# A hybrid decoder trunk on eight cores: the order of the first loads and of the first projections is changed

## What was changed

The vectors of the recurrent gates (lambda and two biases) come in an array of their own, 48 KB, into scratch that is free then; the 416 KB of all vectors move to SyncE's queue, between the rows of the first and of the second tile. GpSimd waits for the gates' vectors before it asks for any weights, and asks for the first W1 block in four parts of two input chunks each. TensorE takes tile 0's sums, then tile 0's projections input chunk by input chunk (four PSUM groups open side by side, each chunk as soon as it is scaled), then the same for tile 1. The rows of group 1 are asked for after chunk 2's projections, those of group 2 after the third gate product of unit 0's MLP.

```diff
--- before.py
+++ after.py
@@ -47,6 +47,7 @@
 
     xT = din("xT", [D, NTOK])
     vecs_d = din("vecs", [128, L, NV])
+    gv_d = din("gv", [128, 3, L, DC])
     gfin_d = din("gfin", [128, DC])
     sta_d = din("sta", [L, 128, DC, 2, NS])
     stb_d = din("stb", [L, 128, DC, 3, NS])
@@ -107,6 +108,8 @@
         psa = st.enter_context(nc.psum_tensor("psa", [128, 8, 512], F32))
         tmpv = [W[0][:, 32 * i:32 * i + 32].rearrange("p (l c) -> p l c", l=L) for i in range(6)]
         ua, xc, Mb, rsn, rs2 = W[2], W[3], W[5], W[6], W[4]
+
+        gv = W[3][:, 0:3 * L * DC].rearrange("p (k l c) -> p k l c", k=3, l=L)
         gC = W[1]
 
         X3f = X[3][:].rearrange("p c n -> p (c n)").bitcast(F32)
@@ -138,7 +141,8 @@
             return W[4 + h][:].bitcast(BF16)[:, 0:4 * w].rearrange("p (c n) -> p c n", c=4)
 
 
-        d_vec, d_gf, d_rg = sem("d_vec"), sem("d_gf"), sem("d_rg")
+        d_vec, d_gv, d_gf, d_rg = sem("d_vec"), sem("d_gv"), sem("d_gf"), sem("d_rg")
+        d_wp = [sem(f"d_wp{i}") for i in range(4)]
         d_x0 = [sem(f"d_x0{i}") for i in range(4)]
         d_xg = [sem("d_xg1"), sem("d_xg2")]
         d_w1 = [sem("d_w1a"), sem("d_w1b")]
@@ -207,7 +211,8 @@
 
         def w1_at(U, c):
             q = (c + U) % 2
-            return wmem[:, q * HALF:q * HALF + OFF6], d_w1[q], 16 * (4 * U + c // 2 + 1)
+
+            return wmem[:, q * HALF:q * HALF + OFF6], d_w1[q], 16 * (4 * U + c // 2 + q)
 
         W6_COUNT = {}
         for U in range(1, NU):
@@ -269,12 +274,7 @@
                 hn, ya, yb, mixed = (X[(U + j) % 4] for j in range(4))
                 xd0 = 8 * (U - 1)
                 if U == 0:
-                    for lt in range(2):
-                        t.wait_ge(a_sq0, 2 * lt + 2)
-                        sums(lt, sqn(0, w) if lt == 0 else v4(SIGA[0], w), sqn(1, w) if lt == 0 else v4(SIGB[0], w),
-                             w, p_s0)
                     t.wait_ge(g_hn, 1)
-                    t.wait_ge(v_h1, 8)
                 else:
                     wp = width(units[U - 1][1])
                     t.wait_ge(v_h1, N16 + 16)
@@ -283,18 +283,26 @@
                 def front(c):
                     i = N8 + c
                     buf, d, n = w1_at(U, c)
-                    t.wait_ge(d, n)
+                    if U > 0 or c > 0:
+                        t.wait_ge(d, n)
                     Wc = buf.rearrange("p (kc s j) -> p kc s j", kc=DC, s=5)
                     ws = lambda s: [Wc[:, k, s, :] for k in range(DC)]
                     if U == 0 and c == 0:
 
                         for lt in range(2):
-                            if lt == 1:
-                                t.wait_ge(v_h1, 16)
-                            one(0 + lt, ws(3), hn, lt, w, p_xr if lt else None, 4)
-                            one(2 + lt, ws(1), hn, lt, w, p_gc if lt else None)
-                            one(4 + lt, ws(2), hn, lt, w, p_ha if lt else None)
-                            one(6 + lt, ws(4), hn, lt, w, p_gr if lt else None)
+                            t.wait_ge(a_sq0, 2 * lt + 2)
+                            sums(lt, sqn(0, w) if lt == 0 else v4(SIGA[0], w),
+                                 sqn(1, w) if lt == 0 else v4(SIGB[0], w), w, p_s0)
+                            for k in range(DC):
+                                if lt == 0 and k % 2 == 0:
+                                    t.wait_ge(d_wp[k // 2], 16)
+                                t.wait_ge(v_h1, 8 * lt + k + 1)
+                                for p, s, halo, done in ((0, 3, 4, p_xr), (1, 1, 0, p_gc), (2, 2, 0, p_ha), (3, 4, 0, p_gr)):
+                                    c0 = HALO + lt * w - halo
+                                    ins = t.matmul(psa[:, 2 * p + lt, 0:w + halo], Wc[:, k, s, :],
+                                                   hn[:, k, c0:c0 + w + halo], start=(k == 0), stop=(k == DC - 1))
+                                    if lt == 1 and k == DC - 1:
+                                        ins.then_inc(done, 1)
                     else:
                         if U == 0:
                             t.wait_ge(v_cx, 3 * i)
@@ -561,7 +569,7 @@
                 a.wait_ge(ln_sem, n)
                 a.activation(out, out, AF.Exp, scale=-0.5).then_inc(rs_sem, 1)
 
-            a.dma_start(out=vecs[:], in_=vecs_d).then_inc(d_vec, 16)
+            a.dma_start(out=gv, in_=gv_d).then_inc(d_gv, 16)
             table("natural_log_exp_and_others")
             a.wait_ge(v_pre, 1)
             a.activation(tmpv[1], tmpv[0], AF.Abs).then_inc(a_pre, 1)
@@ -833,9 +841,8 @@
                 ins.then_inc(v_pre, 1)
                 v.wait_ge(v_pre, step)
 
-            v.wait_ge(d_vec, 16)
-            lam_v = vecs[:, :, V_LAM:V_LAM + DC]
-            chain(v.tensor_scalar(tmpv[0], lam_v, -1.0, None, ALU.mult))
+            v.wait_ge(d_gv, 16)
+            chain(v.tensor_scalar(tmpv[0], gv[:, 0], -1.0, None, ALU.mult))
             v.wait_ge(a_pre, 2)
             tu, tu2, tp = tmpv[3], tmpv[4], tmpv[5]
             chain(v.tensor_scalar(tu, tmpv[1], 2.0, None, ALU.add))
@@ -850,8 +857,8 @@
             chain(v.tensor_scalar(tmpv[2], tmpv[0], 0.0, None, ALU.max))
             chain(v.tensor_tensor(tmpv[2], tmpv[2], tmpv[1], ALU.add))
             v.tensor_scalar(sc05[:], tmpv[2], -4.0, None, ALU.mult).then_inc(v_tab, 1)
-            v.tensor_scalar(hba[:], vecs[:, :, V_RBA:V_RBA + DC], 0.5, None, ALU.mult).then_inc(v_tab, 1)
-            v.tensor_scalar(hbx[:], vecs[:, :, V_RBX:V_RBX + DC], 0.5, None, ALU.mult).then_inc(v_tab, 1)
+            v.tensor_scalar(hba[:], gv[:, 1], 0.5, None, ALU.mult).then_inc(v_tab, 1)
+            v.tensor_scalar(hbx[:], gv[:, 2], 0.5, None, ALU.mult).then_inc(v_tab, 1)
 
 
             def scale1(dst, g, lt, c, gain, done):
@@ -883,6 +890,7 @@
                 v.tensor_tensor(x_sb[:, o, c0:c1], psa[:, 6 + lt, 0:c1 - c0], x_sb[:, o, c0:c1],
                                 ALU.add).then_inc(v_xd if lt else v_xh, 1)
 
+            v.wait_ge(d_vec, 16)
             for lt in range(2):
                 v.wait_ge(a_rs0, lt + 1)
                 for c in range(DC):
@@ -1164,8 +1172,12 @@
                         chain(ins)
                 ins.then_inc(g_pre, 1)
 
-            load_w1(0, 0)
             g_.memset(X[0][:, :, 0:HALO], 0.0).then_inc(g_hn, 1)
+
+            g_.wait_ge(d_gv, 16)
+            for i in range(4):
+                g_.dma_start(out=wmem[:, 1280 * i:1280 * i + 1280],
+                             in_=W1r[0, 0, :, 1280 * i:1280 * i + 1280]).then_inc(d_wp[i], 16)
             g_.dma_start(out=rgw[:], in_=rgw_d[0]).then_inc(d_rg, 16)
             load_w1(0, 1)
             for U, (l, g) in enumerate(units):
@@ -1312,10 +1324,13 @@
                 for h in range(2):
                     s.dma_start(out=x_sb[:, 4 * h:4 * h + 4, c0:c1],
                                 in_=xT_v[:, 4 * h:4 * h + 4, c0:c1]).then_inc(d_x0[2 * lt + h], 16)
+                if lt == 0:
+                    s.dma_start(out=vecs[:], in_=vecs_d).then_inc(d_vec, 16)
             s.dma_start(out=gfin[:], in_=gfin_d).then_inc(d_gf, 16)
-            s.wait_ge(v_h1, 16)
+
             for g in (1, 2):
                 c0, c1 = base(g), base(g) + 2 * width(g)
+                s.wait_ge(p_gb if g == 1 else p_g, 3)
                 s.dma_start(out=x_sb[:, :, c0:c1], in_=xT_v[:, :, c0:c1]).then_inc(d_xg[g - 1], 16)
 
             def state(l):
@@ -1416,6 +1431,7 @@
         vec[:, l, V_LAM:V_LAM + 8] = _fm(np.asarray(rg_lambda)[l], 8)
         vec[:, l, V_FCW:V_FCW + 66] = _fm(np.asarray(ffn_conv_w)[l], 22).reshape(128, 66)
         vec[:, l, V_FCB:V_FCB + 22] = _fm(np.asarray(ffn_conv_b)[l], 22)
+    gv = np.ascontiguousarray(np.stack([vec[:, :, v:v + 8] for v in (V_LAM, V_RBA, V_RBX)], axis=1))
     gfin = _fm(np.asarray(norm_final), 8)
     rgw = np.zeros((L, 128, 2, 8, 128), f32)
     for wi, W in enumerate((np.asarray(rg_w_a), np.asarray(rg_w_x))):
@@ -1442,7 +1458,7 @@
     W5r = W5r.reshape(L, FC // 2, 128, DC * 2 * 256)
     wd_ = np.asarray(ffn_w_down, f32).reshape(L, FC, 128, DC, 128)
     W6r = np.ascontiguousarray(wd_.transpose(0, 3, 2, 1, 4)).reshape(L, DC, 128, FC * 128)
-    weights = {"W1r": W1r, "W2r": W2r, "W3r": W3r, "W5r": W5r, "W6r": W6r, "vecs": vec, "gfin": gfin, "rgw": rgw}
+    weights = {"W1r": W1r, "W2r": W2r, "W3r": W3r, "W5r": W5r, "W6r": W6r, "vecs": vec, "gv": gv, "gfin": gfin, "rgw": rgw}
     sca = np.asarray(state_conv_a, f32)
     scb = np.asarray(state_conv_b, f32)
     srg = np.asarray(state_rglru, f32)
```

## What the kernel has to compute

```python
hn = _rmsnorm(x, norm_mix)
proj = hn @ w_in                                  # (B,T,D_IN): gB, gC, ha, xr, gr, merge
conv_a, nbuf_a = _causal_dwconv(gC * ha, buf_a, conv_a_w)
y_a = (gB * conv_a) @ w_a_out
xc, nbuf_b = _causal_dwconv(xr, buf_b, conv_b_w)
xc = xc + conv_b_b
# in _rg_lru: r = sigmoid(xc @ w_a + b_a); i = sigmoid(xc @ w_x + b_x)
log_a = -RG_C * r * jax.nn.softplus(-lam)         # lam = rg_lambda, a vector per layer
y_b = (jax.nn.gelu(gr, approximate=True) * hs) @ w_b_out
x = x + (sigmoid(gate_a) * y_a + sigmoid(gate_b) * y_b) @ w_o
x = x + (silu(causal_dwconv(hf @ ffn_w_up)) * (hf @ ffn_w_gate)) @ ffn_w_down
```

## The kernel as it stood

| what | value |
|---|---|
| time, median of 3 runs (lowest to highest) | 4649.17 us (4362.89 to 5205.0) |
| the profiled execution: its time, its span | 4363.12 us, 4360.6 us |
| busy share of the span: TensorE, VectorE, ScalarE, GpSimd | 98%, 57%, 45%, 9% |
| granted TensorE clock over the span | 0.997 to 0.998 on all cores |
| TensorE busy in 0 to 30 us, 30 to 40, 40 to 50 | 0, 3.16, 9.83 us |
| TensorE busy in 50 to 60, 60 to 70, 70 to 80, 80 to 90 us | 9.44, 8.54, 8.81, 8.54 us |
| DMA in 0 to 10, 10 to 20, 20 to 30 us | 165, 175, 192 GB/s; busy share 0.81, 1.01, 0.97 |
| DMA in 50 to 60, 60 to 70, 70 to 80 us | 293, 197, 280 GB/s; busy share 1.00, 0.99, 1.01 |
| rows of unit 0, four loads | 696 KB each, 30.5 us to landing (median) |
| rows of groups 1 and 2, two loads | 2768 KB each, issued at 47.66 us |

### Profiler output for the unedited kernel

One profiled execution on the slowest core, in us unless ns is written; L12 is line 12 of the kernel. 1 busy time (PEld: TensorE's weight loads), 2 busy tenths in 40 slices (PEclk: granted clock), 3 DMA queues, 4 the chain that ended last, 5 costly groups with the idle time before them and its releaser, 6 DMA issues.

```text
span 4360.6 us, 75151 instructions; the slowest of 8 cores (4355.9 to 4361.3 us)
## 1 busy us (share of the span) xinstructions
PE 4265.4 (98%) x28848; PEld 2793.4 (64%) x28848; DVE 2493.7 (57%) x3162; ACT 1957.4 (45%) x2298; POOL 405.8 (9%) x900
## 2 busy tenths in 40 slices
PE   5999999999999999999999999999999999999997
PEld 3666666666666666666666666666666666666665
DVE  4556546637636645654663663664565466366463
ACT  4535534623633543453463363354355246336432
POOL 1100001100000000110000010111000001011100
PEclk9999999999999999999999999999999999999999
DMA  7665666565655656566655565556665555556566
GB/s 164 114 113 98 115 112 110 106 115 109 121 109 102 114 108 114 106 113 113 124 108 109 103 119 104 107 107 119 113 125 105 111 108 107 105 105 119 106 114 133
DMA packets 84159, 491.14 MB, mean 113 GB/s; under 512 B 12320, under 2 KB 23584, under 8 KB 39072
## 3 DMA queue, kind: packets, MB, share of 16 engines
q0 software_dynamic: 64512, 461.40, 58.0%
q1 hardware_dynamic: 19152, 24.51, 2.2%
q10 hardware_dynamic: 144, 0.43, 0.0%
HBM read 937.46 MB, written 12.97 MB: 218 GB/s over the span
## 4 chain that ended last, share of the span: by engine, by line
PE 89%; DVE 4%; ACT 3%; issue 2%; DMA 1%; DVEq 0%; ACTq 0%; POOL 0%; SPq 0%; POOLq 0%
PE psa L244 89%; DVE w L905 2%; ACT L557 1%; DVE w L959 1%; DMA x_sb<-xT 1%; ACT w L671 1%; ACT w L661 0%; DVE w L952 0%; DMA wmem<-W1r 0%; DVE x_sb L883 0%; DMA wmem<-W2r 0%; DVE x_sb L866 0%; ACT w L644 0%; DVE X L1016 0%; ACT w L577 0%
## 5 line engine op out<-in xcount | busy, mean ns | idle before, releaser
L244 PE MATMUL psa<-X,wmem 128*128 128x346 bf16 (+3 forms) x23808 | 3541.5, 310 | 20.7 <-DVE w L910 6.2
L244 PEld LDWEIGHTS psa<-X,wmem 128*128 128x128 bf16 x23808 | 2301.0, 97 | 1238.1 <-issue 37.4
L244 PE MATMUL psa<-zz,wmem 128*128 128x346 bf16 (+1 forms) x4224 | 641.4, 311 | 0.0
L244 PEld LDWEIGHTS psa<-zz,wmem 128*128 128x128 bf16 x4224 | 413.3, 98 | 209.2
L781 ACT ACTIVATE w<-w 128x692 f32<-128x692 f32 (+1 forms) x264 | 206.2, 781 | 617.4 <-DVE w L1055 387.3
L557 ACT ACT_TABLE_LOAD x326 | 418.3, 1283 | 7.2 <-PEq L40 1.5
L995 DVE TENSOR_TENSOR w<-w,psa 128x692 f32<-128x692 f32 (+1 forms) x96 | 84.2, 877 | 494.8 <-PE psa L244 494.8
L1052 DVE SCALAR_TENSOR_TENSOR w<-psa,vecs_sb,w 128x692 f32<-128x692 f32 (+1 forms) x264 | 247.9, 939 | 176.6 <-ACT w L794 175.8
L1042 DVE TENSOR_TENSOR zz<-w,psa 128x692 bf16<-128x692 f32 (+1 forms) x264 | 231.5, 877 | 185.7 <-ACT w L781 183.8
L794 ACT ACTIVATE w<-psa,vecs_sb 128x692 f32<-128x692 f32 (+1 forms) x264 | 245.4, 929 | 162.5 <-PE psa L244 160.1
L905 DVE SCALAR_TENSOR_TENSOR w<-psa,vecs_sb,w 128x692 f32<-128x692 f32 (+1 forms) x288 | 269.8, 937 | 49.8 <-ACT w L603 28.9
(11 more groups left out here) (106 smaller groups left out, 2329.7 us busy)
## 6 DMA issues: line engine op xcount, KB each, us to landing
wmem<-W5r POOLq DMA_DIRECT2D x132, 1024.0 KB, 8.9
wmem<-W1r POOLq DMA_DIRECT2D x96, 1280.0 KB, 11.3
wmem<-W2r POOLq DMA_DIRECT2D x96, 1024.0 KB, 8.7
wmem<-W6r POOLq DMA_DIRECT2D x96, 704.0 KB, 8.8
wmem<-W3r POOLq DMA_DIRECT2D x24, 1024.0 KB, 8.6
x_sb<-xT SPq DMA_DIRECT2D x2, 2768.0 KB, 30.7
yT<-x_sb SPq DMA_DIRECT2D x4, 1384.0 KB, 10.3
x_sb<-xT SPq DMA_DIRECT2D x4, 696.0 KB, 31.0
```

Source lines behind the costliest of these rows:

```text
L244: ins = t.matmul(psa[:, bank, 0:n], ws[k], xs[k], start=(start and k == 0), stop=(stop and k == len(ws) - 1))
```

## Forecast, written ahead of the run

TensorE was taken as the bound, 98% busy over the span after 55 us. An earlier start (7 us) plus moved row loads (1 us) gave 8 us off 4363.1, hence 4355 us, range 4340 to 4365.

## Timing with the edit

New time over old: 1.0055, so slower.

| | kernel before | changed kernel |
|---|---|---|
| executions that count, first comparison | 4361.52 to 4364.27 us | 4386.36 and 4387.21 us |
| ratio, 95% interval | | 1.0055 [1.0031, 1.0079] |
| the same two kernels in a second comparison | 4361.47 to 4364.23 us (17) | 4363.46, 4365.53, 4366.84, 4381.68 us |
| ratio, 95% interval | | 1.0016 [1.0001, 1.003] |

A median over all executions of the first comparison (4363.58 before, 4791.19 after) mixes in ones in which a whole die ran at a lower clock (mean 0.82 in the longest of the changed kernel, 5164.63 us); the ratios leave those out. The change made the kernel slower by 0.2 to 0.6%, where 8 us less were forecast, and the first measurement lies outside the range of 4340 to 4365 us.

A forecast was written before the change was run, and what follows sets the result against it.

The forecast's parts named there:

- The first tile's rows earlier: Start of the kernel: first rows at about 18 us instead of 31.4, first tile's sums and projections some 12 us earlier.
- The second tile's rows "near 32 us as before": Start of unit 0: the second tile's rows still need the whole 6.4 MB to pass, so land near 32 us.
- 32 matmuls in about 5 us: Second tile's projections on TensorE: 32 matmuls take about 5 us, ending near 43 us instead of about 52.6.
- The expected 6 us at the first tap: ScalarE's first tap, after the projections: starts near 43 us instead of 49.17, only 6 us earlier.
- The chain behind it: Chunks 0 and 1: ScalarE's first tap and the VectorE chain behind it set the pace; gain taken as 7 us.
- The row loads moved "give back at most 2.9 us and cost part of it": Rows of units 1 and 2 moved later: at most 2.9 us of W1 waits saved, part lost again, 1 us net.
- The forecast's way to a slower end: Vectors reach VectorE last and moved row loads delay weight blocks by a few us each: about 4372 us.

## Afterwards

### Why the prediction was wrong

**The main cause.** Two parts of the change were taken for gains, and neither was. The beginning was rebuilt around the rows of the first tile, but the first unit can go on only with both tiles, and the rows of the second arrived no earlier than before, at 35.3 us in both kernels and not at the 32 us of the forecast: blocks of weights that were not needed yet shared the DMA engines with them. With those weights held back until the rows were in, the kernel took 4350.7 us, 11.8 us less than before. Moving the later row loads merely moved a collision with the weights of the projections (W1), from several short waits to one of 4 to 4.5 us. With the beginning alone (row loads in their old place) the kernel took 1.0002 [0.9992, 1.0013] of the time before; with only the row loads moved, 1.0015 [0.9997, 1.0032]; both together, in a repeat, 1.0016 [1.0001, 1.003]. The last two ratios each include one execution with long cores; without it the medians are 4365.5 us in both, against 4362.5 before and 4363.5 with the beginning alone. The measured 1.0055 of the first comparison has 24 us more on top, from a stretch of 163 us at a granted clock of 0.81 on four of eight cores.

**The first tile's rows earlier: right in kind, too small in size.** Forecast at about 18 us instead of 31.4; measured 10.8 us. Its projections ran from 16.9 us, where some 12 us of lead over 41.6 had been forecast. It bought nothing, because TensorE then stood still for 12 us until the second tile's squares.

**The second tile's rows "near 32 us as before": this step failed.** The 31.45 us in the timeline of before was the second half of the *first* tile; the second tile's rows came later, hidden behind the sums and the root of the first. In the kernel before ScalarE squares them without a wait, as soon as that root is formed, so the timeline does not tell when they landed:

```profile
36.58 2.60 ACT L577 ACTIVATE w<-x_sb 128x1392 bf16<-128x1392 f32 x2
```

What shows it is the small vector that SyncE asks for right behind them. The DMA issues of the kernel before and of the changed one, up to 45 us (KB each, us to landing):

```profile
gfin_sb<-gfin SPq DMA_DIRECT2D x1, 4.0 KB, 31.1
```

The line is the same word for word in both. It is issued at 4.24 and 4.28 us, so that queue is empty at 35.3 us in both kernels. The order of loads changed who comes first, and not when the last row lands: 6.4 MB have to pass at about 200 GB/s either way. That is 3.3 of the 5 us by which the end of the second tile's projections missed its forecast. The mechanism is in the DMA queues, 12 to 18 us on core 2 of the kernel before and then 24 to 30 us of the changed one (q0 weights, q1 rows; packets, MB, share):

```profile
q0 software_dynamic: 133, 0.82, 79.9%
q1 hardware_dynamic: 134, 0.19, 14.9%
```

```profile
q0 software_dynamic: 129, 1.00, 94.5%
q1 hardware_dynamic: 126, 0.15, 9.7%
```

While both had work the queues were served packet for packet, and a packet of weights is 6 to 8 KB (0.82 MB / 133, 1.00 MB / 129), one of rows 1.2 to 1.4 KB. While a large weight block is in flight the rows got a fifth to an eighth of the bytes. The Trainium skill, "DMA: Bandwidth & Descriptors", section "Queues, rings and completion order", states that each DMA engine goes round its queues at packet granularity; the equal counts agree. In the changed kernel this hit exactly the rows that mattered: the second block of weights, not needed until chunk 1, was in flight together with the second tile's rows. Holding that block and the gate weights back until those rows had landed brought them in at 24.7 us, the first tap (ScalarE's first operation on the finished projections) at 35.6 us in the median instead of 48.5 before, and the kernel to 4350.7 us, 11.8 us under the kernel before.

**"32 matmuls in about 5 us": too small, by 1.6 us.** They took 6.59 us, since TensorE had paused and stood at half clock (core 2 of the changed kernel; the granted clock is the third number from the right):

```profile
30.00:40.00 10.00, 2.48 (x8) 1.04 (x8) 0.00 (x0) 1.91 (x2) 0.10 (x1) 0.50 0.27 53
40.00:50.00 10.00, 7.24 (x37) 4.14 (x38) 5.25 (x10) 3.33 (x4) 0.00 (x0) 0.76 0.00 0
```

A granted clock of 0.50 is the lower level, 1.2 GHz. The kernel before had slow first matmuls too: its eight matmuls of sums took the same 2.48 us, and its first 32 projections 5.95 us. So the early start, followed by a pause, did not save them. With the weights held back the sums took 1.35 us; two cores had full clock in the projections behind them and took 4.89 us, the six others 6.17 to 7.62. (The forecast put the old end of these projections at 52.6 us, five sixths into a piece of 48 matmuls that starts at 47.72 us and takes 7.27; they are 32 of the 48, two thirds, and 52.6 is right by that.) The sum then reads: 35.3 + 1.4 (square) + 2.5 (sums) + 1.2 (Ln, Exp) + 0.6 (scale) + 6.6 = 47.6 us, where 43 had been forecast. The expected 6 us at the first tap shrank to 1.5 on that core and to 0.2 in the median.

**The chain behind it: right.** ScalarE's tap, not TensorE's last projection, was named as what paces chunk 0 and 1, and the lead of the tap arrived at the end: with the weights held back, 12.9 us at the tap were still 11.7 us at the end of unit 0's mixing and 12.0 us at the last scaling on the median core, and 11.8 us in the time of the slowest. That the forecast took 7 us where its own tap gave 6 had no reason.

**The row loads moved "give back at most 2.9 us and cost part of it": the sign was wrong.** At ScalarE's first operation on chunk 3 the cores without the clock stretch were 2.3 us ahead of before (88.1 against 90.4). Then the load, issued at 82 us, met the block of weights for chunk 4, issued at 86.5 and landed at 102.8 us (16.3 us), TensorE waited 4.5 us, fell to half clock for 3.4 to 6.8 us, and was 2.2 us behind (107.8 against 105.6). The lag was 2.3 us at the end. By an estimate, a load of 2768 KB takes about 15 us of DMA time wherever it is put (2.77 MB at the 188 GB/s of that stretch). The half clock was no new price of the long wait: the kernel before had 3.4 us of it around a short one, once or twice on each core (core 2, same columns as above):

```profile
70.00:80.00 10.00, 8.81 (x50) 5.18 (x49) 6.13 (x6) 5.31 (x7) 2.92 (x5) 0.83 1.01 280
100.00:110.00 10.00, 8.29 (x46) 4.88 (x47) 6.52 (x8) 6.09 (x7) 2.16 (x4) 0.83 0.61 117
```

With the loads in their old place behind the new beginning one core waited 5.2 us for W1 as well, and the lag at the end was 1.2 us; so the place of the loads was worth 1 to 2 us. Put still later, beside the W2 blocks, the load took 40.8 us: TensorE stood idle for 3 us for a weight block and for 15 us because ScalarE needed those very rows, and the kernel took 4376.6 to 4380.4 us. The vectors, which the forecast feared would reach VectorE last, did not hold it up: its first scaling, at 16.1 us, waited for the root. The forecast's way to a slower end named this delay of weight blocks, but gave it too little weight against 7 us of gain that did not exist.

**The 24 us of the first comparison: not forecast, and only half explained.** In the trace the 0.81 stretch begins 4 to 5 us after the four cores return to full clock from the stall at 100 us, which suggests that the stall sets it off. Two traces speak against it. With only the row loads moved, all eight cores had the stall and 6.8 us at half clock, and none fell. In the profiled execution of the repeat (4460.6 us) core 2 fell to 0.81 at 3912 us, where TensorE had not paused in the 100 us before. The counts are less clear. With the row load in the changed place, 4 of 16 executions that count had long cores (2 of 2 and 1 of 4 of the changed kernel, 1 of 10 with only the loads moved). Without it, 2 of 45 had: none of 7 with the loads put back, none of 7 with the weights held, 2 of 31 of the kernel before. It is thus neither peculiar to the change nor certain with it, and the pause of 15 us in the variant with still later rows set off none in four executions. Whether the change makes it more frequent stays open. What is shown is its price, 18 to 38 us on the cores that are long (4378 to 4399 us), 22 to 24 us in the trace, and that the change costs 2 to 3 us without it.

### What to carry to other kernels

Before a start is rebuilt, name the last transfer that the first full stage needs, and read when it lands, not when the first one does; a small transfer issued behind it on the same queue tells that even where the wait is hidden. Bringing work forward is worth nothing unless that last transfer moves, and what moved it here was to hold back the large loads that were not needed yet, since small row packets lost against large weight packets on the same engines. A bulk load that is moved out of one stage must be priced in the one that it goes to: how many microseconds of DMA time it takes, against how much lead the blocks there have, and when its own data is needed.

### What the runs showed of the hardware

- In the changed kernel's trace a granted clock of 0.81, between the two levels of 1.2 and 2.4 GHz, held for 163 us on two cores of each die while the other two of the same die stayed at 1.00, and ended by itself under unchanged work. The Trainium skill, "TensorE: Matmul & The Clock Gate", Part 1, tells of a peak-current limiter with this very level that takes a whole die and holds while the load lasts; here it took pairs of cores and let go. The same section budgets 1.95 GHz for dense matmuls on all cores; the cores of the kernel before ran at a mean of 0.997 to 0.998 of 2.4 GHz over the 4360 us of its profiled execution.
- Around a wait of 4 to 4.5 us for one block of weights lay 3.4 to 6.8 us at half clock, on cores with and without the change to the beginning; in the kernel before 3.4 us of it lay around a wait of 1.2 us (core 2).
- Two queues on the same engines were served in equal numbers of packets (133 to 134, 129 to 126) with a ratio of bytes of 4 to 7. A load of 2768 KB of rows took 40.8 us beside weight blocks of 1024 KB.
